# Gated delta net on eight cores: the state decayed and updated by VectorE instead of by TensorE and ScalarE

## What was changed

GpSimd no longer builds `gib`, TensorE no longer multiplies it with the old state, and ScalarE no longer copies bank 7 into the state. VectorE reads the bank and writes the new state, in four instructions, one for each head, each with that head's decay as the scalar. The buffers `gib` and the semaphore `e_gi` go. The state's type (bf16) and its double buffer stay.

```diff
 pe_unit, r == 13
-                S = Sb[d_][s_ % 2]
                 pe.wait_ge(s_v, n + 1)
                 pe.wait_ge(e_kg, n + 1)
-                pe.wait_ge(e_gi, n + 1)
                 for h in range(4):
-                    pe.matmul(out=bank(7)[:, 128 * h:128 * h + 128], lhsT=kgb[n % 2][:, h, :], rhs=Vn[n % 2][:, h, :], start=True, stop=False)
-                    ins = pe.matmul(out=bank(7)[:, 128 * h:128 * h + 128], lhsT=gib[n % 2][:, h, :], rhs=S[:, h, :], start=False, stop=True)
+                    ins = pe.matmul(out=bank(7)[:, 128 * h:128 * h + 128], lhsT=kgb[n % 2][:, h, :], rhs=Vn[n % 2][:, h, :], start=True, stop=True)
                 ins.then_inc(s_p3, 1)
 act_unit
-            elif r == 13:
-                act.wait_ge(s_p3, n + 1)
-                if n >= 2:
-                    act.wait_ge(s_po, n - 1)
-                act.copy(out=Sb[d_][(s_ + 1) % 2].rearrange("p h i -> p (h i)"), in_=bank(7)).then_inc(s_s, 1)
 dve_unit
+            elif r == 13:
+                dve.wait_ge(s_p3, n + 1)
+                if n >= 2:
+                    dve.wait_ge(s_po, n - 1)
+                    dve.wait_ge(s_s, n - 1)
+                for h in range(4):
+                    ins = dve.scalar_tensor_tensor(out=Sb[d_][(s_ + 1) % 2][:, h, :], in0=Sb[d_][s_ % 2][:, h, :], scalar=gl[:, 4 * d_ + h, t:t + 1], in1=bank(7)[:, 128 * h:128 * h + 128], op0=ALU.mult, op1=ALU.add)
+                ins.then_inc(s_s, 1)
 pool_unit, r == 10
-                pool.tensor_tensor(out=gib[n % 2], in0=bc(identb.unsqueeze(1), [128, 4, 128]), in1=bc(gl[:, 4 * d_:4 * d_ + 4, t:t + 1], [128, 4, 128]), op=ALU.mult).then_inc(e_gi, 1)
```

More of the change, by code:

```diff
@@ L238, in build_program @@
         kgb = [A.alloc("kgb%d" % i, [128, 4, 128], BF16) for i in range(2)]
-        gib = [A.alloc("gib%d" % i, [128, 4, 128], BF16) for i in range(2)]
         Vb = A.alloc("Vb", [128, 14, 4, 128], BF16)
@@ L251, in build_program @@
         A.release("gTs", "ktok", "vtok", "Ltab", "Rtab", "kgs", "gl", "gate_s", "cwt", "gdnb", "cbd", "Vb",
-                  *["%s%d" % (k_, i) for k_, n_ in (("Dx", 2), ("D2", 2), ("eg", 2), ("qkb", 4), ("Mb", 2), ("kqg", 3), ("kgb", 2), ("gib", 2), ("Rb", 2), ("Yv", 2), ("Vn", 2), ("of", 1), ("oy", 2)) for i in range(n_)],
+                  *["%s%d" % (k_, i) for k_, n_ in (("Dx", 2), ("D2", 2), ("eg", 2), ("qkb", 4), ("Mb", 2), ("kqg", 3), ("kgb", 2), ("Rb", 2), ("Yv", 2), ("Vn", 2), ("of", 1), ("oy", 2)) for i in range(n_)],
                   *["%s%d%d" % (k_, i, j) for k_, n_ in (("Yb", 3), ("Sb", 2)) for i in range(n_) for j in range(2)])
@@ L308, in build_program @@
         d_gdn, d_scr, d_tab = sem("d_gdn"), sem("d_scr"), sem("d_tab")
-        e_dp, e_dx, e_gm, e_ep, e_ex, e_d2, e_qk, e_m, e_kq, e_kg, e_gi = (
-            sem("e_" + k) for k in ("dp", "dx", "gm", "ep", "ex", "d2", "qk", "m", "kq", "kg", "gi"))
+        e_dp, e_dx, e_gm, e_ep, e_ex, e_d2, e_qk, e_m, e_kq, e_kg = (
+            sem("e_" + k) for k in ("dp", "dx", "gm", "ep", "ex", "d2", "qk", "m", "kq", "kg"))
         l_z, l_y, l_v, l_c = sem("l_z"), sem("l_y"), sem("l_v"), sem("l_c")
```

## The program it belongs to

```python
def step(state, inp):
    qg_i, kg_i, u_i, w_i, qk_i, gl_i = inp
    v_new = u_i - jnp.einsum('bhck,bhkv->bhcv', w_i, state)
    o_i = jnp.einsum('bhck,bhkv->bhcv', qg_i, state) + jnp.einsum('bhij,bhjv->bhiv', qk_i, v_new)
    state = state * gl_i[..., None, None] + jnp.einsum('bhck,bhcv->bhkv', kg_i, v_new)
    return state, o_i
```

## Where the time went without the edit

| | before |
|---|---|
| time, median of 3 | 1571.71 us (1569.95 to 1635.71) |
| the profiled execution's own time | 1576.41 us |
| its span on the slowest core | 1574.0 us |
| PE / DVE / ACT / POOL busy | 1285.9 / 619.6 / 667.9 / 548.6 us |
| granted TensorE clock between 590 and 750 us | 1.00 |

### Profiler output for the unedited kernel

How to read it: one execution, slowest core, us unless ns; L and a number is a source line. 1 busy time by engine, 2 the same in 40 slices (tenths; PEclk the granted TensorE clock), 3 DMA queues, 4 the chain that set the end, 5 groups by cost and what they waited for, 6 DMA issues and landing times.

```text
span 1574.0 us, 24772 instructions; the slowest of 8 cores (1562.6 to 1574.0 us)
## 1 busy us (share of the span) xinstructions
PE 1285.9 (82%) x8211; PEld 659.5 (42%) x8211; DVE 619.6 (39%) x999; ACT 667.9 (42%) x1364; POOL 548.6 (35%) x460
## 2 busy tenths in 40 slices
PE   0399346779998799888567888769899999999997
PEld 0154201125444577766423344334344444444443
DVE  5456210014453688888334456443311111111111
ACT  2233125535671699888333465546511111111111
POOL 1044335544421688999432123122111122000022
PEclk9999655569999899999779899979999999999999
DMA  9853220030500000000574001031356611344211
GB/s 189 167 114 68 30 34 1 1 50 10 77 1 1 1 2 3 3 2 2 126 166 97 28 14 25 17 54 21 54 101 108 106 53 54 68 81 72 49 54 54
DMA packets 55848, 85.01 MB, mean 54 GB/s; under 512 B 24074, under 2 KB 37654, under 8 KB 55598
## 3 DMA queue, kind: packets, MB, share of 16 engines
q0 software_dynamic: 25952, 46.44, 18.9%
q1 hardware_dynamic: 29774, 36.99, 8.5%
HBM read 116.54 MB, written 8.59 MB: 79 GB/s over the span
## 4 chain that ended last, share of the span: by engine, by line
PE 58%; ACT 12%; POOL 8%; issue 8%; DMA 6%; DVE 5%; SPq 1%; ACTq 0%; POOLq 0%; DVEq 0%
PE pb L588 15%; PE pb L600 10%; PE pb L759 5%; PE pb L408 4%; PE pb L799 3%; ACT arena L1030 3%; DMA arena<-arena 3%; DMA arena<-w_gu 2%; PE pb L693 2%; PE pb L887 2%; POOL arena L1551 2%; PE pb L401 2%; ACT arena L1000 2%; DVE arena L1333 2%; ACT arena L1052 1%
## 5 line engine op out<-in xcount | busy, mean ns | idle before, releaser
L588 PE MATMUL pb<-arena 128*128 128x512 bf16 x1184 | 258.8, 381 | 8.3 <-DVE arena L431 3.5
L588 PEld LDWEIGHTS pb<-arena 128*128 128x128 bf16 x1184 | 115.5, 98 | 151.6 <-issue 15.2
L600 PE MATMUL pb<-arena 128*128 128x512 bf16 x704 | 152.3, 379 | 0.0
L1309 DVE TENSOR_TENSOR arena<-pb,arena 128x512 bf16<-128x512 f32 x88 | 57.4, 687 | 240.7 <-ACT arena L1026 240.7
L1026 ACT ACTIVATE arena<-pb 128x512 bf16<-128x512 f32 x88 | 48.5, 596 | 230.4 <-PE pb L588 215.0
L1136 ACT CAST arena<-pb 128x512 bf16<-128x512 f32 x224 | 124.6, 606 | 14.6 <-PE pb L891 10.5
L408 PE MATMUL pb<-arena 128*128 128x512 bf16 x320 | 71.0, 384 | 63.6 <-DMA arena<-arena 63.6
L1595 POOL DMA_DIRECT2D arena<-w_gu x42 | 22.6, 538 | 246.4 <-PE pb L588 225.0
L887 PE MATMUL pb<-arena 128*128 128x128 bf16 x896 | 86.8, 219 | 23.7 <-DVE arena L1438 18.7
L600 PEld LDWEIGHTS pb<-arena 128*128 128x128 bf16 x704 | 68.9, 98 | 83.1
L1500 POOL TENSOR_TENSOR arena<-arena 128x512 bf16<-128x512 bf16 x60 | 67.2, 1150 | 73.2 <-ACT arena L1000 73.2
(11 more groups left out here) (222 smaller groups left out, 2457.9 us busy)
## 6 DMA issues: line engine op xcount, KB each, us to landing
arena<-w_gu POOLq DMA_DIRECT2D x44, 512.0 KB, 5.7
arena<-x SPq DMA_DIRECT2D x32, 512.0 KB, 4.5
out<-arena SPq DMA_DIRECT2D x16, 512.0 KB, 2.6
arena<-w_inr POOLq DMA_DIRECT2D x6, 1024.0 KB, 21.3
arena<-w_ckv POOLq DMA_DIRECT2D x4, 1024.0 KB, 8.7
arena<-w_dn POOLq DMA_DIRECT2D x7, 512.0 KB, 8.4
arena<-w_cq POOLq DMA_DIRECT2D x1, 2048.0 KB, 17.9
arena<-w_co POOLq DMA_DIRECT2D x2, 1024.0 KB, 9.9
```

Of the source, the lines that this page charges most:

```text
L588: ins = pe.matmul(out=bank(B + 2 * a_ + nn), lhsT=w_[:, c, a_, :], rhs=h3T[:, c, CS[tg * 2 + nn]], start=c == 0, stop=c == 7)
L600: ins = pe.matmul(out=ep_pair(k)[:, CS[hf]], lhsT=aT[c][:, TS[tt]], rhs=wd[c][:, CS[hf]], start=c == 0, stop=c == NFF - 1)
```

## On the chip

Run time stayed within half a per cent, up by 0.26%.

| | before | after |
|---|---|---|
| time, median | 1604.61 us (6 runs) | 1576.74 us (6 runs) |
| ratio of undisturbed runs, 95% interval | | 1.0026 (1.0014 to 1.0039) |
| the profiled execution's own time | 1576.41 us | 1579.86 us |
| its span on the slowest core | 1574.0 us (core 7) | 1578.3 us (core 1) |
| VectorE / ScalarE / GpSimd busy | 619.6 / 667.9 / 548.6 us | 648.3 / 654.3 / 513.7 us |

Some executions, of the kernel before above all, ran with a die at a lower clock and took longer; the ratio leaves them out and alone compares the two. The change makes the kernel 0.26% slower, about 4 us.

What follows compares the result with a forecast made beforehand. The prediction took VectorE's summed busy time, at 92 to 94% use, to bound both halves of the delta net: 0.4 us more in each of 32 units, +13 us, later stages unchanged, for 1584 us, between 1564 and 1604.

Steps and rivals of the forecast that it cites:

- the prediction's sign: Whole kernel: slower, by +13 us; chance of staying within 2% 0.84, slower by over 2% 0.13.
- VectorE gains 1.0 us a unit: Delta net, each unit: four added VectorE operations of 128 columns, about 0.25 us each back to back, 1.0 us together.
- VectorE becomes the limit in both halves, by its sum of busy time at 92 to 94% use: Delta net: VectorE's sum of 6.4 us early and 8.2 late needs some 6.9 and 8.8 us a unit.
- GpSimd sets the late pace: Last 16 units before the change: GpSimd busy 8.2 us a unit, 98% of its time, sets the pace.
- the relief of 1.18 us a unit: Delta net, each unit: GpSimd loses 1.18 us of work.
- The reduction's wait for GpSimd mostly goes: VectorE's wait before the reduction, 21.6 us in 16 units, should mostly go and pay for the late half.
- The other side: VectorE runs units without gaps at 6.2 and 7.7 us, 0.3 and 0.7 us less each, for 1556 us.

## Review

### Why the prediction's sign held and its size failed

**What happened.** The change is slower by 0.26% because the four state instructions stand in VectorE's queue ahead of the masked product that TensorE's step 3 waits for, and themselves wait there for TensorE. That cost 6.8 us in the early stretch, the first 16 units and the fill of the pipeline (132.1 to 138.9 us). Taking the diagonal matrix off GpSimd gave 3.8 us back in the last 16 units (125.2 to 121.4 us). Three things show the first: between 560 and 630 us TensorE waits for the masked product 10 times in the changed kernel, 3.1 us in all, and never in the kernel before; with one addition of 0.69 us in place of the four instructions of 1.12 us this wait is gone and 4.9 of the 6.8 us come back; with another VectorE instruction shortened by 0.50 us the wait stays, and so does the time. A recurrence that has become too long for TensorE is not it: in this stretch of the changed kernel TensorE never waits for the state update. The chain of waits of the changed kernel, one turn of it (start us, length us, what); L915 is the product that makes the update, L1445 the state update, L1417 the masked product of a younger unit, L876 TensorE's step 3:

```profile
604.69 0.39 PE pb L915 x4
...
605.66 0.15 DVE arena L1445
...
605.92 0.07 DVE arena L1445
...
606.18 0.31 DVE arena L1445
...
606.70 0.69 DVE arena L1417
607.39 0.24 issue
607.63 0.38 PE pb L876
608.01 0.22 PE pb L878 x4
```

From the end of L915 to the start of L876 are 2.55 us in which the chain is not on TensorE; in the kernel before the state was copied by ScalarE at this point, and TensorE had its masked product 1.23 us before it was needed. At eight of the ten turns between 560 and 630 us the chain goes through the masked product like this, at two through a copy of ScalarE, and part of the 2.55 us was slack before, so not all of it adds to each unit.

**"VectorE gains 1.0 us a unit": nearly right.** The four instructions take 1.12 us. One alone takes 0.34 us, where 0.28 was extrapolated, and back to back each next one adds (1.12 - 0.34) / 3 = 0.26 us. For this the Trainium skill, "VectorE: DVE Perf Modes", section on the TRN2 errata, gives 120 cycles and one for each element from PSUM, at 0.96 GHz; for 128 columns that makes an estimate of 0.26 us. The spacing in the trace agrees with it, the 0.34 us of a single one is longer. The sum left one term out: VectorE's doubling mask of step 3, which reads two inputs from SBUF, now overlaps more of GpSimd's operations in the early units, and grew from a median of 520 to 851 ns. It cost nothing that shows: TensorE waited for it once, for 0.3 us, in either kernel.

**"VectorE becomes the limit in both halves, by its sum of busy time at 92 to 94% use": the failed step.** It forecast 0.4 us more for each of 32 units, +13 us; the early units took 0.47 us more (6.64 to 7.11 us), the late ones 0.25 us less (125.2 to 121.4 us for 15), +4 us in all.

- Late, 8.8 us a unit were forecast; the 15 units took 121.4 / 15 = 8.1 us. With one VectorE instruction of the changed kernel shortened by 0.50 us the late stretch moved from 121.4 to 120.6 us; with the state update alone shortened by 0.43 us it took 121.3 us; and with the state still on ScalarE but no diagonal matrix it took 121.2 us. The late floor of about 121 us is therefore not VectorE's; in the chain of waits it runs through TensorE and ScalarE. I read a full engine where the chain went past it.
- Early, the forecast of 0.4 us a unit (6.4 us for 16) agrees with the measured 6.8 us, but not for its reason, so that was luck. Cutting 0.50 us from the VectorE instruction that makes the masked product of queries and keys changed nothing (139.5 us): it runs before the state update, and VectorE then waited for TensorE instead. Cutting 0.43 us from the state update gave 4.9 us (134.0 us), with VectorE still busy for 37.27 of 40 us. What counts is what stands in the queue between a wait and the result that TensorE needs next, not the engine's sum.
- Moving the same four instructions behind the masked product didn't mend it: the early stretch rose to 145.1 us and the late one to 135.0 us, as TensorE then waited for the state itself (0.6 us a unit early, 1.25 us late). The first place was the better of the two, and the state has little room to come later.

**"GpSimd sets the late pace": right.** With the diagonal matrix left out of the kernel before, the late stretch fell by 4.0 us and the early one stayed at 132.1 us. With it kept in the changed kernel the late one rose to 129.3 us. What I had wrong is what comes next: the relief of 1.18 us a unit, 18 us in 15 units, is worth 4.0 us with the state on ScalarE and 7.9 us with the state on VectorE (129.3 to 121.4), as the path over TensorE and ScalarE stands right behind it. From 640 to 920 us TensorE waited 18.8 us before its doubling matmuls in the kernel before, 18.2 of it for VectorE's masks, and 18.0 us in the changed kernel, 12.9 of it for ScalarE's copies.

**"The reduction's wait for GpSimd mostly goes": right**, from 21.6 to 3.5 us.

**The other side**, a faster kernel if VectorE ran its units without gaps at 6.2 and 7.7 us, didn't come: they took 7.1 and 8.1 us.

What stays open: the shares of the early 6.8 us between the wait for the masked product and the copies of ScalarE that follow later in the turn; the 1.9 us of it that the shorter addition didn't give back, which may be the update's own wait for TensorE in VectorE's queue; and which single operation holds the late floor of 121 us. No run took TensorE's or ScalarE's part of that floor apart, and only one other order of VectorE's queue was tried.

### What to carry to other kernels

Where engines in lockstep all show 80 to 98% of busy time, don't take the next limit from the sums of busy time: follow the chain of waits inside that stage, and ask for each moved instruction which result stands behind it in its new queue and who waits for that. Here, removing work off the chain gained nothing (0.50 us a unit), removing it on the chain did (0.43 us a unit: 4.9 us in the early stretch). And split the stage at every change of its pattern before summing: here +6.8 and -3.8 us hid in a total of +4.

### What the runs showed of the hardware

With four more VectorE instructions of 128 columns in each unit of the kernel before, both inputs in SBUF, 100 of the 128 on a core overlapped an operation of GpSimd and took a median of 1243 ns; the 28 that overlapped none took 339 to 347 ns. The state update's, the same operation with one input in a PSUM bank, took 339 to 349 ns all 128 times, though 120 of them overlapped one. The first form made the kernel 5.8% slower, with TensorE's granted clock at 0.87 between 590 and 630 us against 1.00 without it. By the Trainium skill, "SBUF — State Buffer", section "Who interferes with whom", a VectorE instruction with two SBUF inputs contends with a GpSimd instruction that reads SBUF, and one with at most one SBUF input does not (outside some fast modes); both halves of that are as these runs show them. So a change can lengthen a VectorE instruction that nobody touched. The doubling mask of 128 x 256, both inputs in SBUF, took about 445 ns where it overlapped no operation of GpSimd; its median went from 520 to 851 ns with the change.
